# Two more ring slots from the first step on, out of a smaller descriptor scratch, with a plain first block, in a layer kernel that streams its weights

## The chip, the cores and the metric

The kernel runs on all 8 cores of one Trainium2 chip. The time is that of the slowest core in device microseconds (us), lower is better. Cores 1, 3, 5 and 7 do the work, each for 64 of the 256 tokens. Cores 0, 2, 4 and 6 run the same program with row indices out of bounds, so that their gathers bring no data.

## The reference

One transformer layer on x of 256 tokens by 2048 features, in float32:

```python
h = rms_norm(x, g_mix[l])
z = h @ w_in[l]
gq, gk, gv, gr, glr, nq, nkv, ngate, mgate = jnp.split(z, split_points, axis=-1)
o_gla = gla_mixer(gq, gk, gv, gr, glr, ...)      # chunked linear attention, 4 heads, decays
o_nsa = nsa_mixer(q=nq, kv=nkv, ...)             # compressed, selected and windowed keys, 16 heads
merged = gate_a * (o_gla @ w_proj_gla[l]) + gate_b * (o_nsa @ w_proj_nsa[l])
x = x + merged @ w_out[l]
h = rms_norm(x, g_ffn[l])
x = x + (jax.nn.silu(h @ w_ffn_gate[l]) * (h @ w_ffn_up[l])) @ w_ffn_down[l]
return rms_norm(x, g_final)
```

## The kernel before, in words

Every working core streams all weights from HBM, 308 blocks of 1 MB (128 partitions by SB = 2048 floats, 8 KB each). There are three kinds of blocks. 32 key/value blocks (`kv`) hold the columns that every core needs for all 256 tokens; 268 `own` blocks are multiplied with the core's own 64 tokens; 8 `cmp` blocks belong to the compression of keys and values. `stream_order` (from L141) fixes the order: 32 steps, each with one kv block and then the own blocks that `own_of_step` gives it, and after the last step the rest of the own blocks. Before the change, steps 0 to 5 have one own block each (RAMP = 6), steps 6 to 17 about four.

The blocks land in a ring of SLOTS = 8 slots in SBUF; EARLY = 2 more come free in the middle of the run, once unit `gv1` is done. The first SINGLES = 134 blocks are gathered one by one. The other 174 come as PAIRS = 87 pairs of 2 MB into DOUBLE_SLOTS = (8 + 2 + 8) / 2 = 9 double slots; MORE = 8 blocks' worth of room comes free once the last kv block (block 124 of the stream) is done. `place_blocks` and `place_pairs` work out, ahead of time, which slot a block takes and how many blocks must be done before it may be gathered.

GpSimd (from L435) issues all of them as indirect DMAs, L450 for singles and L470 for pairs, in stream order. Before each one it waits for the semaphore `block_done`, or, for the first eight, for the zeroing of the slot: rows that are out of bounds aren't written, so the slots are cleared first, by memsets of GpSimd (L437, slots 1, 4, 6, 7) and VectorE (L1175, slots 0, 2, 3, 5). It also waits for the row index, which SP loads first.

SP (from L395) loads the row index, the parameters and x transposed in four quarters (`x_T`, 512 KB each). Quarter 0 is issued at once. Then SP waits until block 0 has landed, loads the own rows (`h_own_T`) and quarter 1, waits until kv block 1 has landed, loads quarters 2 and 3, waits for kv block 2, and loads constants and small weights.

A kv block s is done in float32r as three products of high and low parts. ScalarE writes h_hi of quarter s for s < 4 (`upper_parts`, L914), then w_hi in two halves (`split`, L942), then the squares of the quarter (`squares`, L921). VectorE writes h_lo (`lower_parts`, L1187), then w_lo in two halves (L1249). The second half of w_hi waits for the previous kv block to be done, the first one for its first half. TensorE multiplies in `kv_block` (L594 for keys, L586 for values), 48 matmuls a block for keys and 24 for values. Own blocks are 8 matmuls of 64 rows (`own_block`, L565). Between them VectorE does the gains of the own rows (`own_gains`, L1223, at step 0), folds of squares (L1194, at steps 2 and 3) and the rest.

The descriptors that GpSimd writes for its gathers live in a scratch of 16 KB in each partition at the foot of SBUF; `base` (L215) starts the kernel's own tensors behind it.

Of the kernel before, what the change touches and what calls it, by code (L numbers as in the profile page):

```python
# [29 lines left out]
CORES = 8  # L30
# [43 lines left out]
Q = 32  # L74
SLOTS, EARLY, MORE = 8, 2, 8


POOL_ZEROES, DVE_ZEROES = (1, 4, 6, 7), (0, 2, 3, 5)

# [26 lines left out]

RAMP, OWN_STEPS = 6, 88
WARM = 5
# [24 lines left out]
def own_of_step(s):  # L133

    def upto(i):
        front = min(i, RAMP) + (OWN_FRONT - RAMP) * max(min(i, FRONT) - RAMP, 0) // (FRONT - RAMP)
        return front + (OWN_STEPS - OWN_FRONT) * max(i - FRONT, 0) // (STEPS - FRONT)

    first, end = upto(s), upto(s + 1)
    return range(first, end)  # L140
# [25 lines left out]
def place_blocks():  # L166

    free, held = deque((s, 0) for s in range(SLOTS)), [0] * (SLOTS + EARLY)  # L170
    places, done = [], 0
    for n in range(SINGLES):
        while not free:
            free.append((places[done][0], done + 1))
            if done == LAST_BLOCK["gv1"]:
                free.extend((SLOTS + i, done + 1) for i in range(EARLY))
            done += 1
        slot, after = free.popleft()
        places.append((slot, held[slot], after))
        held[slot] += 1  # L180
    return places
# [30 lines left out]
def build(nc, wstream, wpairs, x_all, x_rows, own_rows, x_own, rows, consts, params, wsmall, w_gate, w2, out_gains, out):  # L212
    with ExitStack() as ctx:

        base = [16512]  # L215

# [8 lines left out]
        def sb(name, *shape, dt=F32):  # L225
            return at(name, shape, region(4 * int(np.prod(shape[1:]))), dt)
# [8 lines left out]
        ident, same_token, causal_bias = const["ident"], const["same_token"], const["causal_bias"]  # L235
        cmp_bias, cmp_valid, gla_mask = const["cmp_bias"], const["cmp_valid"], const["gla_mask"]
        par = sb("par", P, NPAR)
        row_index = sb("row_index", P, 1, dt=I32)
# [34 lines left out]
        k_cmp_T = sb("k_cmp_T", P, NC4)  # L273
        v_cmp = sb("v_cmp", NCMP, KV_HEADS, HD)
        nmax = sb("nmax", P, 2, 3)
# [27 lines left out]
        def late(name, *shape):  # L303
# [27 lines left out]

        names = """const_landed rows_landed own_T_landed xT_landed0 xT_landed1 xT_landed2 xT_landed3 own_ready h_lo_ready xres_landed pool_zeroed dve_zeroed par_landed x_landed0 x_landed1 ws_landed gate_landed
            masks_landed gains_landed w2_landed out_stored
# [61 lines left out]
        def _(sp):  # L395
# [11 lines left out]
            quarter(0)  # L407
            wait_block(PLACE["kv", 0])
            sp.dma_start(h_own_T[:, :, :], own_rows).then_inc(S["own_T_landed"], 16)
            quarter(1)  # L410
            wait_block(PLACE["kv", 1])
            quarter(2)
            quarter(3)
            wait_block(PLACE["kv", 2])
            sp.dma_start(const_first[:, :], consts[:, 0:FIRST]).then_inc(S["const_landed"], 16)
            sp.dma_start(ws[:, :, :], wsmall).then_inc(S["ws_landed"], 16)
# [18 lines left out]
        def _(pool):  # L435
            def zero(s):
                nc.gpsimd.memset(ring[s][:, :], 0.0).then_inc(S["pool_zeroed"], 1)  # L437

            zero(POOL_ZEROES[0])
            stream_rows = wstream.rearrange("n p c -> (n p) c")  # L440

            def gather(n):

                if n in POOL_ZEROES:
                    pool.wait_ge(S["pool_zeroed"], POOL_ZEROES.index(n) + 1)
                elif n in DVE_ZEROES:
                    pool.wait_ge(S["dve_zeroed"], DVE_ZEROES.index(n) + 1)
                else:
                    pool.wait_ge(S["block_done"], PLACES[n][2])
                nc.gpsimd.indirect_dma_start(  # L450
                    ring[PLACES[n][0]][:, :], None, stream_rows, bass.IndirectOffsetOnAxis(ap=row_index[:, 0:1], axis=0),
                    element_offset=n * P * SB, bounds_check=P - 1, oob_is_err=False).then_inc(S[f"landed{PLACES[n][0]}"], 16)

            pool.wait_ge(S["rows_landed"], 16)
            for n in range(SLOTS):
                gather(n)
                if n in (1, 4, 5):
                    zero(POOL_ZEROES[(1, 4, 5).index(n) + 1])
            nc.gpsimd.memset(ones[:, :], 1.0).then_inc(S["ones_ready"], 1)
# [16 lines left out]
        def _(pe):  # L476
            used = [0]

            def next_block():
# [3 lines left out]
                if n < SINGLES:  # L483
                    slot, held, _ = PLACES[n]
                    pe.wait_ge(S[f"landed{slot}"], 16 * (held + 1))
                    return ring[slot][:, :]
# [393 lines left out]
        def _(act):  # L880
# [24 lines left out]


            act.wait_ge(S["par_landed"], 16)
            nc.scalar.activation(root_junk[:, :], par[:, 0:1], ACT.Square)
# [21 lines left out]
            def split(s):  # L930

                slot, held, _ = PLACES[PLACE["kv", s]]
                act.wait_ge(S[f"landed{slot}"], 16 * (held + 1))
                for half in range(2):
# [181 lines left out]
        def _(dve):  # L1116
# [59 lines left out]

            zero(DVE_ZEROES[0])
            nc.vector.memset(attn[:, :, :], 0.0).then_inc(S["attn_zeroed"], 1)
            for s in DVE_ZEROES[1:]:
                zero(s)  # L1180
# [223 lines left out]
            for s in range(STEPS):  # L1404
                if s < KV_BLOCKS:
                    lower_parts(s)
                split(s)
                if s == 0:
                    own_gains()
                if s == 2:  # L1410
                    fold(1)
# [267 lines left out]
```

## Time and profile before

| | |
|---|---|
| median of 3 runs | 852.47 us (851.17 to 865.1) |
| the profiled execution | 855.15 us |
| its span (core 3, the slowest) | 853.4 us |
| spans of cores 1, 5, 7 | 848.9, 848.0, 849.4 us |
| spans of cores 0, 2, 4, 6 | 763.7 to 765.4 us |
| busy: TensorE, VectorE, ScalarE, GpSimd | 90%, 24%, 17%, 28% |
| moved | 331.29 MB, 388 GB/s over the span |

Times in the rows count from the span's start. The granted clock (PEclk) is a share of TensorE's 2.4 GHz. A busy share of the DMA near 1 means that all 16 DMA engines of the core have work. TensorE's busy share says little by itself, as it counts pipelined matmuls that may be waiting for each other.

### The profile page before, as it was taken

The page shows a single profiled execution, that of the slowest core. Times are in us where ns is not written, and L with a number is a line of the kernel's source. Part 1 is how long each engine was busy: PE and PEld are TensorE (multiplying, and loading weights), DVE is VectorE, ACT ScalarE, POOL GpSimd, SP SyncE. Part 2 cuts the span into 40 slices and gives each one's busy share as a digit, 9 for nine tenths or more (in the row PEclk, how much of TensorE's full clock was granted, in tenths as well). Part 3 has the DMA queues.
Part 4 walks back from the last instruction along what each step waited for, and adds up shares of the span by engine and source line. Part 5 has one row for each costly group of instructions (what it writes and reads, how often), then busy time and mean ns, then how long its engine had stood idle before and what let it go on. Part 6 is the DMA issues. An engine that isn't in the chain of part 4 may idle for free.

```text
span 853.4 us, 9539 instructions; the slowest of 8 cores (763.7 to 853.4 us)
## 1 busy us (share of the span) xinstructions
PE 765.8 (90%) x4158; PEld 393.4 (46%) x4158; DVE 204.1 (24%) x310; ACT 142.4 (17%) x212; POOL 241.5 (28%) x233
## 2 busy tenths in 40 slices
PE   6799999999999999999999999987778787877774
PEld 4577666566567676656444333322222223322221
DVE  5563472322227222222244110100000000000001
ACT  2532442112111221131242000200000000000000
POOL 8222444532333335332310222221121221211100
PEclk9999999999999999999999999999999999999998
DMA  8988899999888999999899999999999999999992
GB/s 274 411 310 333 318 379 396 410 372 361 315 345 311 350 385 369 427 425 413 358 432 429 407 427 432 430 431 430 431 429 431 430 432 431 432 429 432 430 429 115
DMA packets 34324, 331.29 MB, mean 388 GB/s; under 512 B 4069, under 2 KB 4197, under 8 KB 5738
## 3 DMA queue, kind: packets, MB, share of 16 engines
q0 software_dynamic: 31824, 322.98, 91.9%
q1 hardware_dynamic: 2458, 7.70, 2.5%
q8 instruction: 33, 0.54, 0.2%
q14 instruction: 9, 0.07, 0.0%
HBM read 330.13 MB, written 0.52 MB: 387 GB/s over the span
## 4 chain that ended last, share of the span: by engine, by line
PE 62%; DMA 34%; DVE 1%; issue 1%; ACT 1%; DVEq 0%; POOLq 0%; SPq 0%; ACTq 0%
DMA double<-wpairs,row_index 32%; PE bank L565 32%; PE bank L594 16%; PE bank L586 5%; PE bank L698 2%; PE bank L609 2%; DMA x_T<-x_rows 1%; PE bank L761 1%; PE bank L736 1%; DMA ring<-wstream,row_index 1%; PE bank L509 1%; PE bank L746 0%; PE bank L656 0%; PE bank L684 0%; PE bank L758 0%
## 5 line engine op out<-in xcount | busy, mean ns | idle before, releaser
L450 POOL DMA_INDIRECT ring<-wstream,row_index x134 | 146.8, 1096 | 245.4 <-PE bank L594 144.0
L565 PE MATMUL bank<-double,f_T 128*64 128x512 f32 (+1 forms) x768 | 160.8, 562 | 38.5 <-DMA double<-wpairs,row_index 38.5
L470 POOL DMA_INDIRECT double<-wpairs,row_index x87 | 86.4, 993 | 312.6 <-PE bank L565 292.8
L565 PE MATMUL bank<-ring,h_own_T 128*64 128x512 f32 x576 | 129.1, 597 | 0.4 <-DVE h_own_T L1223 0.4
L594 PE MATMUL bank<-h_hi,w_hi 128*128 128x256 f32 x384 | 112.8, 294 | 8.7 <-DVE w_lo L1249 8.7
L565 PEld LDWEIGHTS bank<-double,f_T 128*64 128x64 f32 x768 | 53.6, 136 | 141.1 <-issue 88.4
L1249 DVE TENSOR_TENSOR w_lo<-ring,w_hi 128x1024 fp32r<-128x1024 f32 x64 | 77.6, 1225 | 163.9 <-ACT w_hi L942 163.8
L594 PE MATMUL bank<-h_lo,w_hi 128*128 128x256 f32 x384 | 109.9, 286 | 0.0
L594 PE MATMUL bank<-h_hi,w_lo 128*128 128x256 f32 x384 | 109.9, 286 | 0.0
L942 ACT ACTIVATE w_hi<-ring 128x1024 fp32r<-128x1024 f32 x64 | 66.9, 1057 | 238.6 <-DMA ring<-wstream,row_index 120.7
L565 PE MATMUL bank<-double,act_T 128*64 128x512 f32 x352 | 82.3, 609 | 27.1 <-DMA double<-wpairs,row_index 27.0
L594 PEld LDWEIGHTS bank<-h_hi,w_hi 128*128 128x128 f32 x384 | 75.0, 195 | 17.7 <-issue 17.5
L594 PEld LDWEIGHTS bank<-h_lo,w_hi 128*128 128x128 f32 x384 | 75.0, 195 | 0.1
L594 PEld LDWEIGHTS bank<-h_hi,w_lo 128*128 128x128 f32 x384 | 74.9, 195 | 0.0
L565 PEld LDWEIGHTS bank<-ring,h_own_T 128*64 128x64 f32 x576 | 39.1, 137 | 73.3 <-issue 70.4
L565 PEld LDWEIGHTS bank<-double,act_T 128*64 128x64 f32 x352 | 23.8, 138 | 84.8 <-DMA double<-wpairs,row_index 44.2
L1103 ACT ACTIVATE ffn_gate<-bank,rs 128x512 f32<-128x512 f32 (+1 forms) x6 | 3.9, 654 | 173.6 <-PE bank L565 173.5
L565 PE MATMUL bank<-ring,u_T 128*64 128x512 f32 x128 | 29.0, 598 | 0.0
L565 PE MATMUL bank<-double,m_T 128*64 128x512 f32 x128 | 28.1, 594 | 0.0
L565 PE MATMUL bank<-double,on_T 128*64 128x512 f32 x128 | 27.9, 594 | 0.0
L1143 DVE TENSOR_SCALAR ms<-bank 128x1 f32<-128x1 f32 (+1 forms) x4 | 0.5, 156 | 110.0 <-PE bank L516 109.7
L1542 DVE SCALAR_TENSOR_TENSOR ffn_gate<-bank,rs,ffn_gate 128x512 f32<-128x512 f32 (+1 forms) x6 | 4.2, 706 | 92.9 <-ACT ffn_gate L1103 92.9
(181 smaller groups left out, 556.5 us busy)
## 6 DMA issues: line engine op xcount, KB each, us to landing
ring<-wstream,row_index POOLq DMA_INDIRECT x134, 12.6
x_T<-x_rows SPq DMA_DIRECT2D x4, 512.0 KB, 11.4
h_tok<-x_all SPq DMA_DIRECT2D x2, 1024.0 KB, 8.3
double<-wpairs,row_index POOLq DMA_INDIRECT x87, 38.7
h_own_T<-own_rows SPq DMA_DIRECT2D x1, 512.0 KB
ws<-wsmall SPq DMA_DIRECT2D x1, 512.0 KB
w_gate_sb<-w_gate SPq DMA_DIRECT2D x1, 512.0 KB, 17.2
x_res<-x_own SPq DMA_DIRECT2D x1, 512.0 KB, 8.8
```

What stands on the lines that cost most here:

```text
L450: nc.gpsimd.indirect_dma_start(ring[PLACES[n][0]][:, :], None, stream_rows, bass.IndirectOffsetOnAxis(ap=row_index[:, 0:1], axis=0), eleme ...
L470: nc.gpsimd.indirect_dma_start(double[d][:, :], None, pair_rows, bass.IndirectOffsetOnAxis(ap=row_index[:, 0:1], axis=0), element_offset=m ...
L509: end = nc.tensor.transpose(bank[:, i * P:(i + 1) * P], st[:, i * P:(i + 1) * P], ident[:, :])
L565: end = nc.tensor.matmul(acc_of(name)[j * T:(j + 1) * T, 0:width], stationary(name, k, j), w[:, i * width:(i + 1) * width], start=k == 0 a ...
L586: end = nc.tensor.matmul(pair[t][:, :], h[:, k, rows], w[half][:, cols], start=k == 0 and m == 0, stop=k == KT - 1 and m == 2)
L594: end = nc.tensor.matmul(o, w[half][:, cols], h[:, k, :], start=k == 0 and f % 2 == 0 and m == 0, stop=k == KT - 1 and f % 2 == 1 and m == 2)
L609: end = nc.tensor.matmul(bank[n * HALF:n * HALF + NC4, 0:CMP_HIDDEN], flat[n][:, l, :, :].rearrange("p h j -> p (h j)"), w[:, (4 * n + i) ...
L698: end = nc.tensor.matmul(bank[:, i * SEQ:(i + 1) * SEQ], h_tok[:, t, k * P:(k + 1) * P], attn[:, t, :], start=t == 0, stop=t == NT - 1)
L736: nc.tensor.matmul(pair[0][:, :], q, ksw_T[:, :, g, :], start=True, stop=True)
L761: end = nc.tensor.matmul(o, vsw[:, n, t, g * HD:(g + 1) * HD], p_T[i % 2][:, n, t, :], start=False, stop=n == 1 and t == NT - 1)
L942: nc.scalar.activation(w_hi[half][:, :], part, ACT.Copy).then_inc(S["hi_ready"], 1)
L1249: nc.vector.tensor_tensor(w_lo[half][:, :], part, f32(w_hi[half][:, :]), ALU.subtract).then_inc(S["lo_ready"], 1)
```

## The change

The ring has ten slots instead of eight from the first step on, 80 KB instead of 64. The room comes from the descriptor scratch, 2 KB a partition instead of 16 KB, and from `v_cmp`, which now lies in the tensor of a mask that is no longer needed. With it SINGLES becomes 136, PAIRS 86 and DOUBLE_SLOTS 10.

Block 0 is no longer gathered by GpSimd. It is a plain DMA on ScalarE's queue, the first instruction of that engine, on working and idle cores alike; slot 0 needs no zeroes then. ScalarE zeroes slots 2 and 3 by copying the zeroed `attn` tile, VectorE slots 4 and 5, GpSimd 1, 6, 7, 8 and 9. GpSimd's gather 3 also waits for quarter 2 of x. SP issues quarter 1 right behind quarter 0, quarters 2 and 3 once block 0 has landed, and the own rows after block kv2 has landed. The first three steps have no own block, steps 3 to 5 have two each; from step 6 on the order is the old one. VectorE's `own_gains` moves from step 0 to step 2.

```diff
-SLOTS, EARLY, MORE = 8, 2, 8
-POOL_ZEROES, DVE_ZEROES = (1, 4, 6, 7), (0, 2, 3, 5)
+SLOTS, EARLY, MORE = 10, 2, 8
+POOL_ZEROES, DVE_ZEROES, ACT_ZEROES = (1, 6, 7, 8, 9), (4, 5), (2, 3)
+SCRATCH = 2048
...
-RAMP, OWN_STEPS = 6, 88
+NO_OWN, RAMP, OWN_STEPS = 3, 6, 88
...
-        front = min(i, RAMP) + (OWN_FRONT - RAMP) * max(min(i, FRONT) - RAMP, 0) // (FRONT - RAMP)
+        front = 2 * max(min(i, RAMP) - NO_OWN, 0) + (OWN_FRONT - RAMP) * max(min(i, FRONT) - RAMP, 0) // (FRONT - RAMP)
...
-    places, done = [], 0
+    held[0], places, done = -1, [], 0
...
-        base = [16512]
+        base = [SCRATCH + 128]
...
+        v_cmp = gla_mask[0:NCMP, :].rearrange("p (g d) -> p g d", g=KV_HEADS)
...
             quarter(0)
-            wait_block(PLACE["kv", 0])
-            sp.dma_start(h_own_T[:, :, :], own_rows).then_inc(S["own_T_landed"], 16)
             quarter(1)
-            wait_block(PLACE["kv", 1])
+            sp.wait_ge(S["first_landed"], 16)
             quarter(2)
             quarter(3)
             wait_block(PLACE["kv", 2])
+            sp.dma_start(h_own_T[:, :, :], own_rows).then_inc(S["own_T_landed"], 16)
...
-            zero(POOL_ZEROES[0])
+            for s in POOL_ZEROES[:2]:
+                zero(s)
...
+                elif n in ACT_ZEROES:
+                    pool.wait_ge(S["act_zeroed"], ACT_ZEROES.index(n) + 1)
...
-            for n in range(SLOTS):
+            for n in range(1, SLOTS):
+                if n in POOL_ZEROES[2:]:
+                    zero(n)
+                if n == 3:
+                    pool.wait_ge(S["xT_landed2"], 16)
                 gather(n)
-                if n in (1, 4, 5):
-                    zero(POOL_ZEROES[(1, 4, 5).index(n) + 1])
...
+            act.dma_start(ring[0][:, :], wstream[0]).then_inc(S["first_landed"], 16)
+            act.wait_ge(S["attn_zeroed"], 1)
+            for s in ACT_ZEROES:
+                zeros = attn[:, :, :].rearrange("p (a t) q -> p a (t q)", a=1).broadcast_to([P, 4, COL])
+                nc.scalar.activation(ring[s][:, :].rearrange("p (a c) -> p a c", a=4), zeros, ACT.Copy).then_inc(
+                    S["act_zeroed"], 1)
...
-            zero(DVE_ZEROES[0])
             nc.vector.memset(attn[:, :, :], 0.0).then_inc(S["attn_zeroed"], 1)
-            for s in DVE_ZEROES[1:]:
+            for s in DVE_ZEROES:
                 zero(s)
...
-                if s == 0:
+                if s == 2:
                     own_gains()
-                if s == 2:
                     fold(1)
...
-    nc = bacc.Bacc("TRN2", target_bir_lowering=False, num_devices=CORES)
+    nc = bacc.Bacc("TRN2", target_bir_lowering=False, num_devices=CORES, dynamic_dma_scratch_size=SCRATCH)
```

## Rows read from the trace of the kernel before

**Rows 1.** The page's slices of 21.3 us each: GB/s moved.

```profile
GB/s 274 411 310 333 318 379 396 410 372 361 315 345 311 350 385 369 427 425 413 358 432 429 407 427 432 430 431 430 431 429 431 430 432 431 432 429 432 430 429 115
```

**Rows 2.** The chain of waits in order of time: start us, us, what.

```profile
12.07 12.44 DMA x_T<-x_rows
...
29.23 7.50 PE bank L594 x48
...
159.72 5.94 PE bank L594 x48
...
542.87 32.26 DMA double<-wpairs,row_index
...
799.18 43.80 DMA double<-wpairs,row_index
```

**Rows 3.** Windows: us, each engine's busy us (count), PEclk, DMA share, GB/s.

```profile
404.00:408.00 4.00, 4.00 (x20) 2.85 (x20) 0.52 (x1) 0.52 (x1) 0.00 (x0) 1.00 0.79 328
408.00:412.00 4.00, 4.00 (x22) 1.29 (x18) 0.23 (x1) 1.45 (x2) 2.97 (x3) 1.00 0.56 143
...
476.00:480.00 4.00, 4.00 (x22) 1.40 (x20) 0.00 (x0) 0.00 (x0) 0.99 (x1) 1.00 0.93 356
```

**Rows 4.** Timeline of GpSimd: start us, us, operation [idle before <-releaser].

```profile
408.23 0.99 POOL L470 DMA_INDIRECT double<-wpairs,row_index  x1 [7.10 <-PE bank L586]
...
477.43 0.99 POOL L470 DMA_INDIRECT double<-wpairs,row_index  x1 [6.79 <-PE bank L565]
```

**Rows 5.** The page's DMA queue (packets, MB, share) and issues (median us to landing).

```profile
q0 software_dynamic: 31824, 322.98, 91.9%
...
ring<-wstream,row_index POOLq DMA_INDIRECT x134, 12.6
...
double<-wpairs,row_index POOLq DMA_INDIRECT x87, 38.7
```

**Rows 6.** The cores: us from first to last instruction, mean granted clock.

```profile
core 3: 853.4 us, clock 0.993
...
core 7: 849.4 us, clock 0.990
```

**Rows 7.** Timeline of the start: start us, us, engine line op out<-in [idle before <-releaser].

```profile
4.02 1.13 POOL L450 DMA_INDIRECT ring<-wstream,row_index  x1 [1.46 <-DVE ring L1175]
...
6.47 1.72 ACT L914 ACTIVATE h_hi<-x_T,par 128x256 fp32r<-128x256 f32 x4 [3.06 <-DMA x_T<-x_rows]
...
11.71 2.00 ACT L942 ACTIVATE w_hi<-ring 128x1024 fp32r<-128x1024 f32 x2 [3.52 <-DMA ring<-wstream,row_index]
...
14.17 0.35 PE L594 MATMUL bank<-h_hi,w_hi 128*128 128x256 f32 x1 [3.45 <-DVE w_lo L1249]
...
22.06 1.94 PE L565 MATMUL bank<-ring,h_own_T 128*64 128x512 f32 x8 [0.42 <-DVE h_own_T L1223]
...
29.23 0.54 PE L594 MATMUL bank<-h_hi,w_hi 128*128 128x256 f32 x1 [5.23 <-DVE w_lo L1249]
```

**Rows 8.** Timelines of ScalarE and VectorE between kv blocks.

```profile
37.73 1.04 ACT L921 ACTIVATE sq<-x_T 128x1024 f32<-128x1024 f32 x1
38.68 1.71 ACT L914 ACTIVATE h_hi<-x_T,par 128x256 fp32r<-128x256 f32 x4
...
153.72 2.00 ACT L942 ACTIVATE w_hi<-ring 128x1024 fp32r<-128x1024 f32 x2 [10.04 <-DMA ring<-wstream,row_index]
...
39.00 1.22 DVE L1194 TENSOR_TENSOR sq<-sq 128x1024 f32<-128x1024 f32 x1
40.49 1.67 DVE L1187 SCALAR_TENSOR_TENSOR h_lo<-x_T,par,h_hi 128x256 fp32r<-128x256 f32 x4 [0.27 <-ACT h_hi L914]
42.85 1.23 DVE L1249 TENSOR_TENSOR w_lo<-ring,w_hi 128x1024 fp32r<-128x1024 f32 x1 [0.70 <-ACT w_hi L942]
```

**Rows 9.** Windows in the first kv blocks, with the columns of rows 3.

```profile
15.00:20.00 5.00, 5.00 (x31) 5.00 (x31) 0.16 (x1) 0.00 (x0) 4.57 (x4) 0.66 1.03 403
...
30.00:35.00 5.00, 5.00 (x33) 5.00 (x33) 1.90 (x5) 1.74 (x3) 0.00 (x0) 0.73 0.99 378
```

More of the change, by code:

```diff
@@ L273, in build @@
         k_cmp_T = sb("k_cmp_T", P, NC4)
-        v_cmp = sb("v_cmp", NCMP, KV_HEADS, HD)
         nmax = sb("nmax", P, 2, 3)
@@ L330, in build @@
         tp = banks[6:8]
-        names = """const_landed rows_landed own_T_landed xT_landed0 xT_landed1 xT_landed2 xT_landed3 own_ready h_lo_ready xres_landed pool_zeroed dve_zeroed par_landed x_landed0 x_landed1 ws_landed gate_landed
+        names = """const_landed rows_landed own_T_landed xT_landed0 xT_landed1 xT_landed2 xT_landed3 own_ready h_lo_ready xres_landed first_landed pool_zeroed dve_zeroed act_zeroed par_landed x_landed0 x_landed1 ws_landed gate_landed
             masks_landed gains_landed w2_landed out_stored
@@ L484, in next_block @@
                     slot, held, _ = PLACES[n]
-                    pe.wait_ge(S[f"landed{slot}"], 16 * (held + 1))
+                    if n:
+                        pe.wait_ge(S[f"landed{slot}"], 16 * (held + 1))
+                    else:
+                        pe.wait_ge(S["first_landed"], 16)
                     return ring[slot][:, :]
@@ L932, in split @@
                 slot, held, _ = PLACES[PLACE["kv", s]]
-                act.wait_ge(S[f"landed{slot}"], 16 * (held + 1))
+                if s:
+                    act.wait_ge(S[f"landed{slot}"], 16 * (held + 1))
+                else:
+                    act.wait_ge(S["first_landed"], 16)
                 for half in range(2):
```

## The prediction

> **What bounds the kernel now.** I read the page's slices first, then the chain of waits in order of time, then the timelines at the two places where the chain changes hands. In the slices the stream of weights runs at 427 to 432 GB/s, without a gap, over the last third of the span, and at 311 to 411 GB/s in most slices before that [rows 1]. The chain says who holds it back there [rows 2]: from 29.23 us it stands on TensorE, block after block, up to 542 us, and from 542.87 us on it stands on the landing of pairs. Before 29 us the chain is all start-up: 12.44 us of it is one quarter of x, issued at 12.07 and landed at 24.51. So there are two regimes with a hand-over. In the first one TensorE is late and the ring is full: GpSimd waits for a free slot before it can gather. In the second the DMA queue is late, and the end comes when the last byte has come. The time of the second regime is fixed by bytes over rate; its start is set by how far the stream has got when TensorE last held it up.
>
> The last two such places are seen in the DMA windows [rows 3] and in GpSimd's timeline [rows 4]. In 404 to 408 us the DMA share is 0.79, in 408 to 412 0.56: 0.21 x 4 + 0.44 x 4 = 2.6 us idle, because the first pair, issued at 408.23, had waited 7.10 us for the last key/value block. In 476 to 480 the share is 0.93, 0.3 us idle, before a pair that waited 6.79 us for a slot. After that there is no gap. Both places are hung on TensorE's clock, not on the DMA's. Two things therefore move the end: TensorE's chain starting earlier (x us), and the stream standing further ahead when it stops for a slot (the slots).
>
> **Which execution.** The profiled one took 855.15 us, with a span of 853.4 on core 3, so 1.75 us lie around the span. Its last pair took 43.80 us from issue to landing [rows 2] against a median of 38.7 [rows 5], and core 7 ended at 849.4 [rows 6]: some 4 us of core 3 are a late straggler in the last pair. The median of the runs shown, 852.47, is 2.7 below the profiled run. I work out a difference and take it from the median.
>
> **Two more slots.** One block is 1 MB, at 430 GB/s 2.44 us of the DMA queue [rows 1]. The block order, and so what must be done before the last key/value block, stays. With ten slots and the two early ones, twelve single blocks instead of ten can lie ahead of TensorE; two more are gathered as singles (136, not 134) and one pair less follows. At 400 us the queue goes on with two blocks that now have slots, but it had also stood two blocks further before, so it runs dry at the same moment and idles the same 2.6 us; it only does so two blocks further on. The pair that waited until 477.43 has its counterpart two blocks later in the stream, waiting for the same block of TensorE. So at each stall the stream stands 2 MB ahead: 2 x 2.44 = 4.9 us. Bounds: 0 if the stall gets longer by what the slots give, 4.9 + 2.6 + 0.3 = 7.8 if the stalls went as well. I take 4.9, as both stalls end on a fixed block of TensorE.
>
> **The start.** Now the first key/value block waits for zeroes, for the row index and for the gather issue (4.02 us), and its split starts at 11.71 [rows 7]. The other quarters of x wait behind it on SP, so quarter 1 lands at 24.51 and TensorE idles 5.23 us before block kv1 at 29.23. After the change:
>
> - The first block goes out by a plain transfer on ScalarE's queue at about 0.8 us, quarters 0 and 1 at 1.66 and 2.1. That is 2 MB with nothing else beside it for some 4 us; from data at about 2.3 us and at 410 GB/s it has passed by 7.2. The first 3 MB that way are there at about 7 us, not 11.7.
> - ScalarE zeroes two slots first. Two passes over 1,024 columns take 2.00 us [rows 8], one alone some 1.05, so two slots of 2,048 take 2 x 2.1 = 4.2, behind the table load: free at 6.7 to 6.9. That is no later than quarter 0 (landed 6.47 now, h_hi from then [rows 7]); with the block beside it I take 7.3. So the zeroing is hidden by the wait for quarter 0; without that cover it costs up to 4.2 us.
> - From h_hi's start to the first product it is now 1.7 us of h_hi, then w_hi and w_lo: from 11.71 to 14.17 2.46 us. VectorE's h_lo (1.6) stands between, so 7.3 + 1.7 + 1.6 + 1.3 = 11.9, say 12.0. Gain against 14.17: 2.2 us.
> - kv0 runs half its time at half clock (7.5 instead of 5.94 us). It follows an idle 3.45 us and the granted clock of 15 to 20 us is 0.66, a mean of stretches at 1.2 and at 2.4 GHz; the same is seen after the 5.23 us (0.73 in 30 to 35, [rows 9]), where kv1 takes 7.50 against 5.94 later [rows 2]. I let kv0 keep its slow stretch; kv1 follows it at once and loses its own: gain 1.6.
> - The idle 5.2 us before kv1 goes, and 0.4 before the first own block [rows 7]: gain 5.6. Quarter 1 and block 1 land at 9 to 10 us, needed from 12 on; quarter 2 and block 2 at 11 to 14, needed at 21.
> - New stalls. In steps 0 to 2 there is no own block of 1.87 us to hide ScalarE and VectorE. From the end of one key/value block they do w_hi (1.0), squares (1.04), h_hi (1.71), then h_lo (1.67) on VectorE and w_lo (1.23) [rows 8]: 6.65 us to the next block's first half, against 5.94 of TensorE. That is 0.7 us before kv2. Before kv3 VectorE has also the own gains (1,024 columns in two operands, as the fold) and a fold (1.22) ahead of h_lo: 7.8 - 5.94 = 1.9 less what the late kv2 gives back, 1.2. Cost 1.9. The folds of step 3 (two of 1.22 and smaller ones) lie beside kv3 and two own blocks.
> - New waits. GpSimd's gather 3 waits for quarter 2 (about 11 us), with gathers 4 to 9 and three zeroings of 1.8 behind it: issued from 11.5 on, at 1.3 us each and 3.1 with a zeroing, the last near 25. The DMA queue needs 2.44 a block and has the own rows and 1.5 MB of small weights to move in between, and block 3 is first split at 29: hidden. SP's own rows wait for kv2 (about 14) and are wanted at 27; what is queued behind them on SP (constants, small weights) is wanted from 35 on: hidden.
> - The own blocks of steps 0 to 2 are only moved (steps 3 to 5 now have two each). On TensorE they cost the same there.
>
> Sum x = 2.2 + 1.6 + 5.6 - 1.9 = 7.5 us. Bounds: 3 (first product at 14, both slow stretches kept, stalls doubled) to 11 (first product at 11, no slow stretch at all).
>
> Does the stream follow? TensorE then wants blocks 7.5 us earlier. Its tightest key/value block now is kv12, split from 153.72 (just landed) and used at 159.72 [rows 2, 8]: 6 us. The stream gains the 4.9 of the slots, as far as it finds idle time, and slices 3 to 5 (310, 333 and 318 GB/s against 430, of 21.3 us each) hold 16 us of it [rows 1]. Margin 6 - 7.5 + 12 = 10 us. It follows.
>
> **The small scratch.** The queue made 31824 packets for 134 + 87 transfers, 9 on each of 16 engines a transfer [rows 5]. A pair takes 38.7 us to land at 4.9 each, so eight are queued, 72 packets an engine; ten pairs would be 90. No row shows a queue with less room. Cost: 0 if the room holds two or more pairs in flight (a pair after an idle queue needs some 10 us, two in flight are 5 each, hardly over 4.87); if fetching them from a smaller ring slowed the queue by 3%, 0.03 x 430 = 13 us. I take 0. The Trainium skill (DMA: Bandwidth & Descriptors, Terms) gives a descriptor 16 bytes; I estimate from it 2,048 / 16 = 128 a ring, or 14 transfers of 9, more than the ten that can be open. By that rule, too, the cost is 0.
>
> The idle cores now read block 0 as well, beside their neighbours. The trace shows them only reading x at the start. The Trainium skill (HBM Reference, Specifications) has each of two streaming cores at about 358 GB/s: by that page the first 2 MB take 5.9 instead of 4.9 us, and x would be 1 us less.
>
> **Total:** 4.9 + 7.5 = 12.4 us; 852.47 - 12.4 = 840.1 us. The profiled execution gives 842.7 with its straggler, 838.5 without.
>
> **Rivals.**
> 1. The start gives more (0.12): first product near 10.5 us, no slow stretch, and a stall gone: 4.9 + 11 + 1.5 = 17.4, 835 us. For it: one gap of 5 us less for the clock; against it: the chain of h_hi, h_lo, w_lo is all there still.
> 2. The start gives little (0.17): three queues share the first 10 us, quarter 0 or block 2 comes late, TensorE idles again before kv1 or kv2. Rows for it: quarter 1 took 12.44 us for half a MB with the gathers beside it [rows 2]. x = 2 to 3, 845 us.
> 3. The slots give nothing (0.05): another wait sets both stalls, only x is left: 845 us.
> 4. The ring of 2 KB is the bound (0.04): GpSimd waits for room, or packets come slower. It decides from 3% on the last 430 us, which eats the 12.4; at 8%, 34 - 12 = 22 us slower, 874 us. Against it: eight to ten transfers of nine packets are a small queue.
> 5. The forecast (0.62), own range 837 to 843.
>
> Over 2% faster (below 835.4) takes most of rival 1 and little else: 0.12; slower by over 2%: 0.03; within 2%, about what a measurement of this kernel can tell from no change: 0.85. Range 834.5 to 847.
>
> **What would show it.** First w_hi at 9 instead of 11.7 and first product at 12; kv1 directly behind kv0, gaps of about 0.7 and 1.2 us before kv2 and kv3, one slow stretch of the clock; the sixth step's end 7.5 us earlier; the first pair issued near 400.7 with the same DMA gap beside it; last landing 12 us earlier. Wrong would be a gather of GpSimd that takes much over 1 us in the pair stage, a share below 1 after 490 us, or a last key/value block that ends at the old time.

## The result and the profile after

The changed kernel takes 844.25 us (median of 4 runs, 843.3 to 847.05) beside 852.89 us of the kernel before (four executions; three gave the 852.47 of the forecast): the ratio is 0.9899 [0.9865, 0.9934], a gain of 8.6 us where 12.4 were forecast. It lies within the range of the forecast, 834.5 to 847, outside its own range of 837 to 843, and within 2% of the time before. A ratio compares the kernel with the kernel before on the same chip, over executions in which no die's cores show a lowered clock (the others are some per cent longer), and a gain in us is that ratio's share of 852.9 us, not the difference of two medians of different chips. The profiled execution took 843.3 us, with a span of 841.5 on core 5. The page of the changed kernel, slices as in [rows 1], queue and issues as in [rows 5]:

```profile
span 841.5 us, 9542 instructions; the slowest of 8 cores (768.9 to 841.5 us)
...
GB/s 252 401 427 387 314 391 386 391 370 396 305 328 323 349 380 387 425 426 400 354 429 432 407 431 431 431 431 430 431 430 430 433 430 431 431 428 432 430 431 199
...
q0 software_dynamic: 31824, 321.93, 92.5%
...
double<-wpairs,row_index POOLq DMA_INDIRECT x86, 43.2
```

The picture of before stands: the last third of the span runs at 428 to 433 GB/s without a gap. A pair now takes 43.2 us from issue to landing instead of 38.7: one more pair, 4.87 us, is queued ahead of it. The first slice is the odd one: 252 GB/s, less than the 274 of before, although the change was made to have more there.

The chain of waits of the changed kernel, in order of time (start us, us, what), beside [rows 2]:

```profile
1.66 10.31 DMA x_T<-x_rows
...
16.76 14.41 PE bank L602 x96
...
38.77 5.99 PE bank L602 x48
...
157.29 5.94 PE bank L602 x48
...
399.35 5.67 PE bank L594 x24
...
787.09 44.05 DMA double<-wpairs,row_index
```

The 12.44 us for quarter 1 are gone and kv1 follows kv0 at once (96 products in one piece). But now quarter 0 stands in the chain: issued at 1.66, landed at 11.97, where before it had landed by 6.47 [rows 7]. kv12 starts at 157.29 instead of 159.72, and the last pair lands at 787.09 + 44.05 = 831.1 instead of 843.0. (The rows before are of core 3, with its straggler, these of core 5; the table below compares core by core.)

The timeline of the start, changed kernel, beside [rows 7]:

```profile
8.44 1.13 POOL L453 DMA_INDIRECT ring<-wstream,row_index  x1 [4.14 <-DMA row_index<-rows]
...
2.47 3.71 ACT L919 ACTIVATE ring<-attn 128x2048 f32<-128x2048 f32 x2
10.04 0.20 ACT L922 ACTIVATE root_junk<-par 128x1 f32<-128x1 f32 x1 [3.86 <-DMA par<-params]
11.99 1.70 ACT L928 ACTIVATE h_hi<-x_T,par 128x256 fp32r<-128x256 f32 x4 [1.75 <-DMA x_T<-x_rows]
...
16.76 0.55 PE L602 MATMUL bank<-h_hi,w_hi 128*128 128x256 f32 x1 [8.64 <-DVE w_lo L1265]
...
32.03 0.36 PE L602 MATMUL bank<-h_hi,w_hi 128*128 128x256 f32 x1 [0.88 <-DVE w_lo L1265]
...
38.77 0.36 PE L602 MATMUL bank<-h_hi,w_hi 128*128 128x256 f32 x1 [0.75 <-DVE w_lo L1265]
```

ScalarE's zeroing of two slots takes 3.71 us (4.2 forecast) and is hidden: ScalarE then waits 3.86 us for the parameters and 1.75 for quarter 0. TensorE idles 8.64 us before its first product, not 3.45. The new stalls before kv2 and kv3 are 0.88 and 0.75 us, as forecast in kind (0.7 and 1.2).

The small loads are best seen in the issues of the first 30 us (KB each, median us from issue to landing). First the kernel before, then the changed one:

```profile
par<-params SPq DMA_DIRECT2D x1, 52.0 KB, 2.0
row_index<-rows SPq DMA_DIRECT2D x1, 0.5 KB, 2.0
```

```profile
ring<-wstream ACTq DMA_DIRECT2D x1, 1024.0 KB, 9.1
...
par<-params SPq DMA_DIRECT2D x1, 52.0 KB, 8.8
row_index<-rows SPq DMA_DIRECT2D x1, 0.5 KB, 6.8
```

Half a KB of row index takes 6.8 us instead of 2.0. It stands on SP's queue, the block of 1 MB on ScalarE's, and both are issued at the same moment (timeline of the changed kernel):

```profile
0.75 0.40 ACTq L915 DMA_DIRECT2D ring<-wstream  x1
0.75 0.38 SPq L398 DMA_DIRECT2D row_index<-rows  x1
```

Windows of the changed kernel, columns as in [rows 3]:

```profile
4.00:6.00 2.00, 2.00 (x4) 0.86 (x3) 1.69 (x1) 2.00 (x2) 0.29 (x1) 1.00 0.81 185
6.00:8.00 2.00, 2.00 (x5) 0.57 (x4) 0.00 (x0) 0.18 (x1) 0.00 (x0) 1.00 0.99 236
...
14.00:16.00 2.00, 0.00 (x0) 0.00 (x0) 2.00 (x5) 2.00 (x3) 0.00 (x0) 0.50 1.01 420
...
30.00:32.00 2.00, 1.15 (x10) 0.95 (x8) 1.89 (x3) 0.81 (x1) 1.21 (x2) 1.00 1.04 432
...
404.00:408.00 4.00, 4.00 (x19) 1.57 (x19) 0.75 (x1) 1.97 (x2) 1.74 (x2) 1.00 0.47 158
408.00:412.00 4.00, 4.00 (x21) 1.19 (x17) 0.00 (x0) 0.00 (x0) 1.98 (x3) 1.00 0.88 348
...
476.00:480.00 4.00, 4.00 (x20) 1.29 (x18) 0.00 (x0) 0.00 (x0) 1.18 (x2) 1.00 0.93 336
```

From 6 to 8 us the DMA share is 0.99, so the engines are full, and yet they move 236 GB/s; from 30 to 32 a share of 1.04 moves 432. The forecast took 410 GB/s for the first 2 MB. The trace of the kernel before, core 3, had such a window too:

```profile
4.00:6.00 2.00, 2.00 (x3) 0.78 (x3) 1.69 (x1) 0.00 (x0) 1.71 (x2) 1.00 0.98 242
```

By 14 us the clock is granted at 1.2 GHz (0.50) while TensorE idles. At the hand-over 404 to 412 idles 0.53 x 4 + 0.12 x 4 = 2.6 us, as before, and 476 to 480 has 0.93 as before: both gaps are kept, as forecast. (The two windows ahead of them, with shares of 0.91 and 0.95, idle 0.6 us more on this core.)

All four working cores, from their chains and timelines (us). x is how much earlier TensorE starts the last piece of 24 products in the chain (5.67 us, near 400 us); what is left of the last landing beyond x is the slots' share:

| core | first product, changed | that piece, before | changed | x | last pair landed, before | changed | earlier | less x |
|---|---|---|---|---|---|---|---|---|
| 1 | 14.26 | 401.25 | 395.77 | 5.5 | 838.6 | 829.9 | 8.7 | 3.2 |
| 3 | 16.45 | 401.77 | 398.14 | 3.6 | 843.0 (the pair before it: 834.4) | 830.2 | | |
| 5 | 16.76 | 401.26 | 399.35 | 1.9 | 837.6 | 831.1 | 6.5 | 4.6 |
| 7 | 15.20 | 402.07 | 398.12 | 4.0 | 839.0 | 829.7 | 9.3 | 5.3 |

x is 3.7 us on the mean, where 7.5 was forecast; the slots give some 4.4 on the three cores without the straggler, where 4.9 was forecast.

x is a difference of two single executions, and the same start isn't the same each time: with the old start this piece begins between 395.95 and 402.38 us in the traces of three kernels (mean 400.8), with the new one between 395.73 and 400.03 in three (mean 397.2). Their difference, 3.6, agrees with the 3.7 of the table; a single core's x says little.

### The profile page after: what moved, and what is told of

Same layout as the page of the kernel before. It is cut to its first block, busy times and chain, and to the rows that moved or that the text cites. A ratio compares the mean times of both kernels' runs of the same rounds, so it can differ in the third digit from the quotient of the medians.

```text
span 841.5 us, 9542 instructions; the slowest of 8 cores (768.9 to 841.5 us)
## 1 busy us (share of the span) xinstructions
PE 763.2 (91%) x4158; PEld 393.3 (47%) x4158; DVE 200.9 (24%) x308; ACT 146.4 (17%) x214; POOL 240.1 (29%) x234
## 4 chain that ended last, share of the span: by engine, by line
PE 64%; DMA 31%; DVE 2%; ACT 1%; issue 1%; SPq 0%; DVEq 0%; POOLq 0%; ACTq 0%
PE bank L573 33%; DMA double<-wpairs,row_index 30%; PE bank L602 16%; PE bank L594 5%; PE bank L706 2%; PE bank L617 2%; DMA x_T<-x_rows 1%; PE bank L769 1%; PE bank L744 1%; PE bank L517 1%; PE bank L754 0%; PE bank L664 0%; PE bank L692 0%; DVE w_lo L1265 0%; PE bank L766 0%
## 5 line engine op out<-in xcount | busy, mean ns | idle before, releaser
L453 POOL DMA_INDIRECT ring<-wstream,row_index x135 | 144.9, 1074 | 243.1 <-PE bank L602 117.8
L573 PE MATMUL bank<-double,f_T 128*64 128x512 f32 (+1 forms) x768 | 159.9, 561 | 34.2 <-DMA double<-wpairs,row_index 34.2
L594 PE MATMUL bank<-w_hi,h_hi 128*128 128x512 f32 x64 | 25.8, 404 | 0.0
## 6 DMA issues: line engine op xcount, KB each, us to landing
x_T<-x_rows SPq DMA_DIRECT2D x4, 512.0 KB, 10.7
double<-wpairs,row_index POOLq DMA_INDIRECT x86, 43.2
```

The source lines that it names most:

```text
L453: nc.gpsimd.indirect_dma_start(ring[PLACES[n][0]][:, :], None, stream_rows, bass.IndirectOffsetOnAxis(ap=row_index[:, 0:1], axis=0), eleme ...
L573: end = nc.tensor.matmul(acc_of(name)[j * T:(j + 1) * T, 0:width], stationary(name, k, j), w[:, i * width:(i + 1) * width], start=k == 0 a ...
L594: end = nc.tensor.matmul(pair[t][:, :], h[:, k, rows], w[half][:, cols], start=k == 0 and m == 0, stop=k == KT - 1 and m == 2)
```

## Experiments

### One part at a time

These three variants take the terms of the sum apart: the slots with the old start (its scratch has to be small, or ten slots find no room), the new start with the old eight slots, and the scratch alone.

```diff
 # slots_only, against the kernel before
-SLOTS, EARLY, MORE = 8, 2, 8
+SLOTS, EARLY, MORE = 10, 2, 8
-POOL_ZEROES, DVE_ZEROES = (1, 4, 6, 7), (0, 2, 3, 5)
+POOL_ZEROES, DVE_ZEROES = (1, 4, 6, 7, 8, 9), (0, 2, 3, 5)
+SCRATCH = 2048
-        base = [16512]
+        base = [SCRATCH + 128]
+        v_cmp = gla_mask[0:NCMP, :].rearrange("p (g d) -> p g d", g=KV_HEADS)
...
-                if n in (1, 4, 5):
+                if n in (1, 4, 5, 6, 7):
...
+    nc = bacc.Bacc("TRN2", target_bir_lowering=False, num_devices=CORES, dynamic_dma_scratch_size=SCRATCH)
```

> The kernel before with ten slots, the small scratch and v_cmp in the mask, and nothing of the new start. Theory A (the slots put the stream two blocks ahead at the last stall): 4.9 us less than before, 848 us, a ratio near 0.994; the last full step's value block ends where it did (about 407 us on core 3), and the last pair lands 4.9 us earlier. Rival B (the gain of the change is the start alone, another wait sets the stalls): 0, 852 to 853 us.

```diff
 # start_only, against the changed kernel
-SLOTS, EARLY, MORE = 10, 2, 8
+SLOTS, EARLY, MORE = 8, 2, 8
-POOL_ZEROES, DVE_ZEROES, ACT_ZEROES = (1, 6, 7, 8, 9), (4, 5), (2, 3)
+POOL_ZEROES, DVE_ZEROES, ACT_ZEROES = (1, 6, 7), (4, 5), (2, 3)
```

> The changed kernel with eight slots. Theory A: what is left is the shift of TensorE's chain, 2 to 5 us by core in the changed kernel's trace, 3.7 in the mean: 849 us, ratio 0.996, and with slots_only the two add up to the 8.6 of the change. Rival B: 844 us as the changed kernel. Rival C (the start only pays with more slots to fill): 0 or less.

```diff
 # scratch_only, against the kernel before
+SCRATCH = 2048
-        base = [16512]
+        base = [SCRATCH + 128]
...
+    nc = bacc.Bacc("TRN2", target_bir_lowering=False, num_devices=CORES, dynamic_dma_scratch_size=SCRATCH)
```

> The kernel before with a descriptor scratch of 2 KB and nothing else. Theory A (eight to ten open transfers of nine packets an engine fit): ratio 1.000 within 0.003, gathers in the pair stage at 0.99 us, pairs every 4.86 us. Rival D (the small ring slows issue or packets, and hides some of the gain that was forecast, 12.4 against 8.6 us): 3 to 4 us slower, ratio 1.004.

Measured: the slots alone 847.37 us, 0.9948 [0.9931, 0.9965], a gain of 4.4 us; the start alone 849.69, 0.9977 [0.9956, 0.9999], a gain of 2.0; the scratch alone 851.63, 1.0001 [0.9984, 1.0018], nothing. 4.4 + 2.0 = 6.4 is less than the 8.6 of the whole, but the intervals (1.5 us either way for the slots, 1.8 for the start) cover the difference. The chain of the slots alone (core 5), then of the start alone (core 1):

```profile
402.38 5.67 PE bank L587 x24
...
791.54 44.12 DMA double<-wpairs,row_index
```

```profile
799.15 39.00 DMA double<-wpairs,row_index
```

With the slots alone TensorE is no earlier (402.38 against 401.26 on core 5), and the last pair still lands at 791.54 + 44.12 = 835.7 instead of 837.6, on the slowest of its cores; on the other three it lands at 829.8 to 834.2. (On core 3, the earliest, the piece of 24 products starts at 395.95 in this execution although the start is the old one, so part of that is chance.) With the start alone the time from issue to landing stays at 39 us and only x is left (that piece starts at 400.03 on this core, against 401.25). From that piece to the last landing it is 436.4 to 438.5 us on every core with eight slots (before, the scratch alone, the start alone; without the straggler), and 431.6 to 434.1 with ten (the slots alone, the changed kernel twice). The slots act behind 400 us, the start ahead of it. So two separate gains, each of the mechanism that was forecast for it; the slots have nearly their forecast size, the start has not.

### Which load stands in whose way

Theory: block 0, issued first, stands in the DMA engines ahead of the row index, the parameters and quarter 0. In the first variant SP issues it between quarters 0 and 1, in the second ScalarE does, once the parameters are there, behind its first zeroing.

```diff
 # block_behind_quarter, against the changed kernel
             quarter(0)
+            sp.dma_start(ring[0][:, :], wstream[0]).then_inc(S["first_landed"], 16)
             quarter(1)
...
-            act.dma_start(ring[0][:, :], wstream[0]).then_inc(S["first_landed"], 16)
```

> The changed kernel with block 0 issued by SP between quarters 0 and 1 instead of by ScalarE ahead of everything. Theory E (the forecast missed because row index, parameters and quarter 0 queue behind the first 1 MB: row index 8.4 instead of 2.7 us, parameters 9.8 instead of 3.2, quarter 0 12.0 instead of 6.5): row index and parameters land near 3, quarter 0 near 6.5, the first product comes at 12 instead of 16.8 on the slowest core, and the time is 3 to 5 us under the changed kernel's 844.3, so 840 us, ratio 0.985. Rival F (the three queues share the first 10 us whatever the order): first product still at 14 to 17, 844 us.

```diff
 # small_loads_first, against the changed kernel
-            act.dma_start(ring[0][:, :], wstream[0]).then_inc(S["first_landed"], 16)
...
             for s in ACT_ZEROES:
+                if s == ACT_ZEROES[1]:
+                    act.wait_ge(S["par_landed"], 16)
+                    act.dma_start(ring[0][:, :], wstream[0]).then_inc(S["first_landed"], 16)
```

> The changed kernel with block 0 still on ScalarE's queue, but issued behind the first of ScalarE's two zeroings and once the parameters have landed. Theory E (only what is ahead in the DMA engines counts, not which queue it is on): row index at 2.7, parameters at 3.2, quarter 0 at 6 to 7, quarter 1 ahead of or beside block 0, first product at 12 to 14 on the slowest core, 840 to 841 us, ratio near 0.987, as with the block behind the quarter. Rival G (it is SP's queue, with one order for all, that helps): 844 us as the changed kernel.

The first gave 840.77 us, 0.9874 [0.984, 0.9907]. Its issues in the first 30 us and its chain, core 5:

```profile
par<-params SPq DMA_DIRECT2D x1, 52.0 KB, 3.5
row_index<-rows SPq DMA_DIRECT2D x1, 0.5 KB, 2.1
```

```profile
2.12 8.79 DMA ring<-wstream
...
13.40 14.27 PE bank L603 x96
```

The row index is back at 2.1 us and the parameters at 3.5. Quarter 0 has left the chain, block 0 has entered it: it lands at 10.9, and the first product comes at 13.40 instead of 16.76 (12.35 to 14.12 on all four). It is still not 12: the block takes 8.8 us from issue to landing, hardly less than in front (9.1).

The second gave 844.45, 0.989 [0.9829, 0.9951], the time of the changed kernel, and missed its expectation. Its ScalarE timeline and the first product, core 3:

```profile
4.49 0.38 ACTq L919 DMA_DIRECT2D ring<-wstream  x1
...
7.36 1.70 ACT L930 ACTIVATE h_hi<-x_T,par 128x256 fp32r<-128x256 f32 x4 [0.44 <-DMA x_T<-x_rows]
13.86 2.00 ACT L961 ACTIVATE w_hi<-ring 128x1024 fp32r<-128x1024 f32 x2 [4.79 <-DMA ring<-wstream]
...
16.32 0.55 PE L602 MATMUL bank<-h_hi,w_hi 128*128 128x256 f32 x1 [7.82 <-DVE w_lo L1267]
```

Now quarter 0 is there at 7.3, the very value of the forecast, and the first product is no earlier than in the changed kernel, for block 0, issued at 4.49, lands at 13.8. Taken together, the three orders say that block 0, quarter 0 and the small loads share one slow stretch, and each order only decides which of them comes late. The first product needs all of them. The time is also what the rival expectation gave, that SP's queue with its one order is what helps. That isn't tested apart: the block was issued at 3.2 to 4.5 us here, at 2.12 in the first variant, so queue and moment changed together.

### What is left of the start

Three variants stand on the block behind the quarter: without the wait of gather 3 for quarter 2, with twice as many warming products before the first real one, and, for the price of the moved own blocks, with the own blocks back in steps 0 to 2.

```diff
 # no_quarter_wait, against block_behind_quarter
-                if n == 3:
-                    pool.wait_ge(S["xT_landed2"], 16)
 # longer_warm, against block_behind_quarter
-WARM = 5
+WARM = 10
 # own_blocks_kept, against block_behind_quarter
-        front = 2 * max(min(i, RAMP) - NO_OWN, 0) + (OWN_FRONT - RAMP) * max(min(i, FRONT) - RAMP, 0) // (FRONT - RAMP)
+        front = min(i, RAMP) + (OWN_FRONT - RAMP) * max(min(i, FRONT) - RAMP, 0) // (FRONT - RAMP)
...
             sp.wait_ge(S["first_landed"], 16)
+            sp.dma_start(h_own_T[:, :, :], own_rows).then_inc(S["own_T_landed"], 16)
             quarter(2)
...
-            sp.dma_start(h_own_T[:, :, :], own_rows).then_inc(S["own_T_landed"], 16)
...
+                if s == 0:
+                    own_gains()
                 if s == 2:
-                    own_gains()
```

> Block 0 behind quarter 0, and gather 3 no longer waits for quarter 2. The queue's dip at 18 to 22 us (share 0.88 and 0.67) should go. Theory A (the end is set by TensorE's chain and two stalls, both far behind): no gain, 840.8 us, unless quarters 2 and 3, now with the gathers beside them, come later than 21 and 27 us and hold up kv2 and kv3; then 1 to 5 us slower. Rival H (the idle queue of the start is paid at the end): the 0.9 us of the dip are gained.

> Block 0 behind quarter 0, and ten instead of five warming products, so that TensorE is busy until about 13 us. Theory I (the slow stretch of kv0 comes from the 4.5 to 6.6 us idle ahead of it): granted clock 1.0 from 12 to 20 us, kv0 in 5.9 to 6.5 instead of 8 us, 2 us less: 838.8 us, ratio 0.985. Rival K (the clock falls with the first dense products whatever came before): kv0 as long as now, and where the warming runs past 13 us the start is later by that.

> Block 0 behind quarter 0, but one own block in each of steps 0 to 5 as before the change, with the own rows loaded ahead of quarter 2. Theory A (moving own blocks costs TensorE nothing and only exposes stalls): the own rows must be there for TensorE at 22 us, they land at 19 to 20; kv2 and kv3 start without a stall, since an own block of 1.87 us covers 0.7 and 1.2; 1 us faster to 1 us slower than block_behind_quarter_2. Rival M (the moved own blocks are what lets kv1 follow kv0): kv1 waits for quarter 1 and own rows, 3 to 5 us slower, 844 us.

**No wait for quarter 2**: 841.51, 0.9867 [0.9794, 0.9939], the time of block_behind_quarter. GpSimd issues earlier, quarter 3 lands at 24.3 to 25.8 us and is not missed. But the own rows, which SP loads behind kv2's landing, now land at 28.5 to 30.2 us, and VectorE waits for them ahead of kv3. The chain, and TensorE before kv3, core 1:

```profile
19.01 10.35 DMA h_own_T<-own_rows
```

```profile
34.73 0.36 PE L601 MATMUL bank<-h_hi,w_hi 128*128 128x256 f32 x1 [1.96 <-DVE w_lo L1263]
```

The stall before kv3 is 1.4 to 2.0 us instead of 0.75, and kv3 starts at 33.9 to 35.6 us, as with the wait (33.0 to 35.3). So one wait has taken the other's place.

**Longer warming**: 840.76, 0.9848 [0.9754, 0.9942], with three executions behind it; the trace says more. Timeline of TensorE, a window with the columns of [rows 3], and the chain, all of core 3:

```profile
13.62 0.36 PE L603 MATMUL bank<-h_hi,w_hi 128*128 128x256 f32 x1 [0.70 <-DVE w_lo L1265]
...
34.17 0.35 PE L603 MATMUL bank<-h_hi,w_hi 128*128 128x256 f32 x1 [1.94 <-DVE w_lo L1265]
```

```profile
14.00:16.00 2.00, 2.00 (x19) 2.00 (x19) 0.61 (x1) 0.96 (x4) 0.00 (x0) 1.00 0.99 303
```

```profile
11.15 10.33 DMA x_T<-x_rows
...
22.26 9.42 DMA ring<-wstream,row_index
```

TensorE now idles 0.4 to 1.5 us before its first product instead of 4.5 to 6.6, and at 14 to 16 us the clock is granted at 2.4 GHz (1.00) where block_behind_quarter has 0.66 on this core and 1.2 GHz (0.50) on the other three; the slow stretch of kv0 is gone on all four cores. But kv3 waits 1.94 us here, where the changed kernel has 0.75: its block 3 comes from gather 3, which waited for quarter 2 until 21.5. The wait that cost nothing a moment ago is now on the chain of three of the four cores. kv3 starts at 33.5 to 34.2 us, against 33.0 to 35.3 in block_behind_quarter, and the last pair lands at 826.0 to 826.5, against 826.0 to 828.0: three cores gain 1.3 to 1.7 us, and core 3, where block_behind_quarter was early already, gives 0.5 back.

**Own blocks kept**: 844.97, 0.9902 [0.9878, 0.9926], 3.7 us slower than block_behind_quarter on the same chip. That is the time which its rival expectation gave, but not by the wait for quarter 1 which that one named. Its chain, core 7:

```profile
22.74 9.66 DMA ring<-wstream,row_index
...
34.88 7.46 PE bank L603 x48
```

This isn't the clean price of the own blocks. With an own block in each step, kv2 is no longer stream block 2 but block 4, and that too is gathered behind the wait for quarter 2, issued at 22.74 and landed at 32.4; kv2 starts at 34.88 with a slow stretch of its own (7.46 us), while block_behind_quarter starts kv3 at 33.0 to 35.3. The run shows that moving the own blocks is worth keeping with this order of gathers; what they cost by themselves stays open.

### A scratch small enough to bind

```diff
 # scratch_512, against the changed kernel
-SCRATCH = 2048
+SCRATCH = 512
```

> The changed kernel with a descriptor scratch of 512 bytes, a quarter of the change's. Theory A (a pair after an idle queue lands in 10 us and moves in 4.86, so three open pairs are enough): 844 us, but GpSimd's gathers in the pair stage get longer or wait, as no more than a few fit. Rival D (small rings cost): pairs further apart than 4.86 us, 5% of the last 430 us or more, 865 us and up.

848.97 us, 0.9957 [0.9927, 0.9987], a gain of 3.7 us where the changed kernel has 8.6: by the two ratios it is 4.9 us slower. The page's issues; then waits of GpSimd (total us, count, longest us); then GpSimd's timeline and a window of core 3:

```profile
double<-wpairs,row_index POOLq DMA_INDIRECT x86, 14.1
```

```profile
POOL double L475 <- issue: 262.3, 68, 4.9
```

```profile
605.09 0.99 POOL L475 DMA_INDIRECT double<-wpairs,row_index  x1 [3.86 <-PE bank L573]
```

```profile
600.00:610.00 10.00, 8.31 (x38) 2.45 (x36) 0.00 (x0) 0.00 (x0) 2.00 (x3) 1.00 1.01 434
```

Where the ring is full, GpSimd can't issue: one pair each 4.87 us, after a wait of 3.9 on the mean (262.3 / 68), at the pace of the queue. Each lands 14.1 us after its issue instead of 43.2, so three are in flight. The rate does not suffer (434 GB/s). What is lost, as I read it, is the lookahead: slots are free, but nothing more is queued into them. TensorE's piece of 24 products is no later than in the changed kernel (395.5 to 397.3 us), and from there to the last landing it is 435.4 to 438.2 us, about what eight slots take (436.4 to 438.5): the loss is about what the two slots give. The Trainium skill (DMA: Bandwidth & Descriptors, Terms) gives a descriptor 16 bytes; my estimate by it is 512 / 16 = 32, three transfers of 9, and the trace agrees with 14.1 / 4.87 = 2.9. By the same count 2,048 bytes hold 14 transfers, and the scratch alone cost nothing.

### Putting it together

```diff
 # best_start, against longer_warm
 # ScalarE: the squares of a block behind the next block's h_hi
+                if 1 <= s <= KV_BLOCKS:
+                    squares(s - 1)
                 split(s)
-                if s < KV_BLOCKS:
-                    squares(s)
 # VectorE: own gains and the first fold one step later
-                if s == 2:
+                if s == 3:
                     own_gains()
```

> Block 0 behind quarter 0, ten warming products, and the two stalls of the early key/value blocks taken out: VectorE's own gains and first fold move behind the split of kv3, and ScalarE's squares of a quarter come after the next quarter's h_hi. Theory A (stalls of 0.8 us before kv2 and kv3 in the chain, or 0.7 and 1.2 as forecast, and everything that TensorE gains by the sixth step reaches the end): 1.5 us less than longer_warm, 3 us less than block_behind_quarter_2: 837 to 838 us. Rival L (from 12 us gained on, the first steps are bound by the loads, not by the split chain): as longer_warm, 839 to 840 us.

> The block-behind-quarter kernel once more, beside the changed kernel: 840.8 us, ratio 0.9875.

> The changed kernel, unaltered, on the chip of the other three. 0.990 of the kernel before, 844 us; over 2 us above block_behind_quarter_2 if the order of the first loads is the cause, the same as it if the difference was one between chips.

The two repetitions on that chip gave 841.28, 0.9859 [0.9828, 0.989], for the block behind the quarter, and 842.91, 0.9881 [0.9853, 0.9908], for the changed kernel: the order of the first loads is worth 1.6 us here and 2.1 by the ratios of the first time, and the intervals overlap. The combination took 839.3 to 840.9 us in three executions, 0.9834 [0.9796, 0.9872], not the 837 to 838 of its expectation; its margin over block_behind_quarter_2 is within the intervals. Its chain on core 5 and then on core 1:

```profile
11.21 9.55 DMA x_T<-x_rows
...
21.54 9.67 DMA ring<-wstream,row_index
```

```profile
44.74 7.47 PE bank L603 x48
```

On core 5 quarter 2 and gather 3 (landed at 31.2) bound kv3, as with longer warming. On core 1 (and 3) VectorE's moved own gains and folds stand ahead of w_lo of the next key/value block, which starts at 44.74 with a slow stretch (7.47 us), and kv0, after 1.94 us of idle TensorE, has its own again (7.48 us). Ten warming products didn't reach to the first real one on these two cores. The work moved out of one step was late again one step on. Longer warming without the wait for quarter 2 wasn't tried. By the trace above it would need the own rows earlier as well, or kv3 waits for them.

## Why the prediction was right, and where it was wrong

**Right: two regimes, hung on two places.** The stall before the first pair idles 2.6 us in the two windows as before (404 to 408 had 0.47 and 408 to 412 0.88), the one at 476 kept 0.93, and nothing idles after it. A start earlier by x moves all of it by x.

**Right: the slots, two blocks, 4.9 us.** Alone they gave 4.4 [3.0, 5.9]; by core, the last landing less x, 3.2 to 5.3. From the piece near 400 us to the last landing it is 437.7 us on the mean of eleven cores with eight slots and 432.7 on that of twelve with ten, 5.0 less. Rival 3 (nothing) is out.

**Right: the scratch costs nothing.** 1.0001 [0.9984, 1.0018] alone. Rival 4 named GpSimd's wait for room or slower packets. The wait exists, but begins somewhere between 2 KB and 512 bytes, and there the rate is kept.

**Right: the stalls of steps 2 and 3.** 0.88 + 0.75 = 1.6 us where 0.7 + 1.2 = 1.9 were forecast. The zeroing by ScalarE is hidden, and kv1 follows kv0 at once: the 5.6 us of idle time are gone. From the first product to the piece near 400 us it is 387.0 to 387.9 us before and 381.5 to 382.9 after, 5.2 less on the mean, where 1.6 + 5.6 - 1.9 = 5.3 was forecast. So this part of x held on all four cores, and the miss lies ahead of the first product.

**Wrong: "The first 3 MB that way are there at about 7 us, not 11.7."** This is the term that was mis-sized, the 2.2 us for an earlier first product, and it is the mechanism of rival 2 (quarter 0 late; TensorE didn't idle again before kv1). The sentence has a slip of its own: block 0 and quarters 0 and 1 are 2 MB, as the sum before it says. The step took 410 GB/s from the first byte on, from slices of a stream under way [rows 1], and had quarter 0 at 7.3 and the first product at 12.0. What the runs showed in its place:
- Block 0, issued at 0.75 us, held up what came beside and behind it. From issue to landing the row index went from 2.0 to 6.8 us, the parameters from 2.0 to 8.8; quarter 0 landed at 12.0 on core 5. The forecast saw the block beside quarter 0, not ahead of it, and never asked when the parameters and the row index would land, which h_hi and all gathers need.
- The DMA engines moved 185 to 310 GB/s from 4 to 10 us at shares of 0.81 to 0.99, as 242 at 0.98 in the kernel before could have told. The plain MB of block 0 took 6.1 to 9.6 us in the three orders (changed kernel twice 6.1 to 9.3, behind the quarter 7.7 to 9.5, small loads first 9.3 to 9.6).
- The first product came at 14.3 to 16.8 us instead of 12.0. On the mean of the four cores that is 1.5 us later than before (15.7 against 14.2), where 2.2 earlier was forecast, and 5.2 - 1.5 is the measured x of 3.7. After 8.64 us of idle TensorE kv0 and kv1 took 14.41 us on core 5 instead of 13.44, for the stretch at 1.2 GHz was longer; on cores 1 and 3 they took 13.26 and 13.47.
- The new waits were hidden with less to spare than forecast: gather 3 was issued at 19.56 us, not 11.5, and the own rows at 20.94, not 14 (core 5). On core 7 they landed at 32.2 and VectorE waited 0.34 us for them.

For core 3, on which the forecast was built, the terms close: 7.5 - (16.45 - 12.0) = 3.1 us, and 3.6 were measured. Rival 2's price was 845 us, the measurement 844.25. The block behind the quarter gave 840.77 and 841.28, near the forecast of 840.1, but not by its start: its first product comes at 12.4 to 14.1 us, and by the ratios it gains 10.7 and 12.0 us, not 12.4.

The experiment with the small loads first shows that quarter 0 at 7.3 was not wrong in itself. It was wrong together with a block that lands at 9: both want the same slow 10 us. The Trainium skill (HBM Reference, Specifications) has 358 GB/s for each of two streaming cores, from which I estimate 5.9 us for these 2 MB; the trace has 185 to 310 GB/s from 4 to 10 us, below that, so that share would not have given the size of the miss.

**Open.** Why the queue is slow in its first 10 us isn't settled: the idle cores load at the same time, and no run took their loads away. Whether SP's queue or the moment of issue made the block behind the quarter better isn't either, nor why the same start differs by some 6 us between executions (395.95 to 402.38 us for the piece near 400).

## What to carry to other kernels

A load that is put first is not only early, it is ahead: ask for each transfer of the first microseconds what it now stands in front of, the smallest ones too, whichever queue they are on. Price the first transfers by the windows of the start, not by the rate of a stream under way. Extra buffers for a stream help by what more can be queued when the consumer is late; they need free slots and room in the queue for the requests, and the time from issue to landing tells which of the two binds.

## What the hardware showed beside that

- Queues of different engines are not independent at the start: 0.5 KB issued on SP's queue took 4.9 to 6.8 us beside 1 MB issued at the same moment on ScalarE's, 2.0 to 2.3 without it.
- A full DMA share isn't full rate: 0.99 of share moved 236 GB/s at 6 to 8 us, and 1.04 moved 432 at 30 to 32. The kernel before had 0.98 with 242 at 4 to 6.
- The granted clock after an idle time: after 8.64 us it stood at 0.50 from 14 to 22 us, after 0.70 us (longer warming, core 3) it stayed at 1.00. Short gaps weren't always harmless: in the combination, on core 1, gaps of 0.63 and 0.67 us at 43 to 45 us were followed by 0.50 at 46 to 48. The 48 products of one kv block take 6.0 us at the high level, 7.2 to 8.5 with a stretch at the low one.
- A ring of 512 bytes lets GpSimd queue three pairs and holds it 3.9 us on the mean before each further one, at an unchanged 434 GB/s.
